# A two-layer decoder trunk: its opening and two of its norms computed in another way

## The diff under test

Four things change. (a) At the start, TensorE takes the memory's squares tile by tile, behind three products whose result is not used. (b) Panel 1 is transferred ahead of x; x's squares are added up on VectorE (`first_squares`), and the one product with ones that is left stands between the two layers of `memory_kv`, which waits for the scaled memory one tile at a time. (c) Norms 2 and 4 sum squares with the tokens on the partitions, in five columns (`token_norm_sums`), take root and reciprocal over 128x5, and spread the result over the partitions by six products with the identity; the scaling reads it from PSUM. (d) The single product of the second layer's inputs goes to other banks (4 and 5).

```diff
             panel(0)
+            panel(1)
             sp.dma_start(xT, x_in).then_inc(in_x, 16)
-            for i in range(1, 4):
-                panel(i)
+            panel(2)
+            panel(3)
...
+        BLOCKS = (0, P, 2 * P, 3 * P, TT_ - P)
+        SPREADS = ((0, 0, P), (1, P, 2 * P), (2, 2 * P, HALF), (2, HALF, 3 * P), (3, 3 * P, TP), (4, TP, TT_))
+        rms_t, rstd_t = rstd[:, 0:5], rstd[:, 8:13]
...
+        def idle_work(pe, b, n):
+            for _ in range(n):
+                pe.matmul(bank(b)[:, 0:256], ident, common_ap[:, 0:256], start=True, stop=True)
...
-            def square_sums(k):
-                pe.wait_ge(sq_ready, k + 1)
+            def first_norm_sums():
+                pe.wait_ge(dve_step, SQUARES_ADDED)
                 for half in range(2):
-                    last = mm(both(3)[:, half, :], ones, halves_of(sq[:, k % 2, :])[:, half, :],
-                              start=k == 0, stop=k == KT - 1)
+                    last = mm(both(3)[:, half, :], ones, halves_of(rstd)[:, half, :], start=True, stop=True)
                 last.then_inc(sq_used, 1)
...
+            def token_norm_sums(n):
+                pe.wait_ge(sq_added, 6 * n)
+                for ci, at in enumerate(BLOCKS):
+                    mm(bank(6)[:, ci:ci + 1], sq_sum[:, at:at + P], ones[:, 0:1], start=True, stop=True)
+                pe.wait_ge(sq_ready, (n + 1) * KT)
+                for ci, at in enumerate(BLOCKS):
+                    last = mm(bank(7)[:, ci:ci + 1], sq[:, 1, at:at + P], ones[:, 0:1], start=True, stop=True)
+                last.then_inc(sq_used, 1)
+                pe.wait_ge(dve_step, RSTD_READY[n])
+                for ci, lo, hi in SPREADS:
+                    half, at = lo // HALF, BLOCKS[ci]
+                    last = mm(both(3)[:, half, lo - HALF * half:hi - HALF * half],
+                              rstd_t[:, ci:ci + 1].to_broadcast([P, P]), ident[:, lo - at:hi - at], start=True, stop=True)
+                last.then_inc(pe_step, 1)
...
             def memory_sums():
                 pe.wait_ge(in_common, 16)
-                pe.wait_ge(mem_sq, KT)
+                idle_work(pe, 5, 3)
                 for k in range(KT):
+                    pe.wait_ge(mem_sq, k + 1)
                     last = mm(bank(0)[:, 0:MEM], ones, sqm[:, k, :], start=k == 0, stop=k == KT - 1)
...
             memory_sums()
-            for k in range(KT):
-                square_sums(k)
-            memory_kv()
+            memory_kv(0)
+            first_norm_sums()
+            memory_kv(1)
...
             def norm(n, gain):
+                if n in RSTD_READY:
+                    dve.wait_ge(sq_used, n + 1)
+                    own(dve.tensor_copy(rms_t, bank(6)[:, 0:5]))
+                    tt(rms_t, rms_t, bank(7)[:, 0:5], ALU.add).then_inc(dve_step, 1)
                 dve.wait_ge(std_ready, n + 1)
-                own(dve.reciprocal(rstd, rstd))
+                if n in RSTD_READY:
+                    dve.reciprocal(rstd_t, rms_t).then_inc(dve_step, 1)
+                    dve.wait_ge(pe_step, RSTD_SPREAD[n])
+                else:
+                    own(dve.reciprocal(rstd, rstd))
+                over = both(3) if n in RSTD_READY else halves_of(rstd)
                 for k in range(KT):
-                    stt(out=hT[:, k, :], in0=xT[:, k, :], scalar=gain[:, k:k + 1], in1=rstd, op0=ALU.mult,
-                        op1=ALU.mult).then_inc(h_ready, 1)
+                    stt(out=halves_of(hT[:, k, :]), in0=halves_of(xT[:, k, :]), scalar=gain[:, k:k + 1], in1=over,
+                        op0=ALU.mult, op1=ALU.mult).then_inc(h_ready, 1)
...
+            def first_squares():
+                for k in range(1, KT):
+                    dve.wait_ge(sq_ready, k + 1)
+                    if k > 1:
+                        dve.wait_ge(dve_step, k - 1)
+                    tt(rstd, rstd, sq[:, k % 2, :], ALU.add).then_inc(dve_step, 1)
             memory_kv()
+            first_squares()
             norm(0, C["g_mix"][:, 0, :])
```

More of the change, by code:

```diff
@@ L331, in build @@
         pe_step, dve_step = sem("pe_step"), sem("dve_step")
-        MEM_SS, VG_DONE, PKV_DONE, BA_DONE, GT_DONE, LENGTHS_DONE = 1, 2, 3, 4, 5, 6
-        GATE_PRE, GATES_READY, GEXP_PRE = 1, 2, 3
+        MEM_SS, VG_DONE, PKV_DONE = 1, 2, 3
+        BA_DONE, GT_DONE, LENGTHS_DONE = 5, 6, 7
+        RSTD_SPREAD = {2: 4, 4: 8}
+        SQUARES_ADDED, GATE_PRE, GATES_READY, GEXP_PRE = 7, 10, 11, 12
+        MS_READY, RSTD_READY = {2: 8, 4: 13}, {2: 9, 4: 14}
         pe_out = sem("pe_out")
@@ L539, in _ @@
                     sp.wait_ge(*read_out(ubase["gdn_in"] - 1, "c21"))
-                    sp.wait_ge(sq_used, KT + 2)
+                    sp.wait_ge(sq_used, 3)
                     sp.dma_start(mkv[1], mem_out[1]).then_inc(in_mkv1, 16)
@@ L1795, in single @@
                     for half in range(2):
-                        last = mm(both(3)[:, half, :], view(ring[slot], KT, 256)[:, k, 0:P], halves_of(hT[:, k, :])[:, half, :],
+                        last = mm(both(3 - l)[:, half, :], view(ring[slot], KT, 256)[:, k, 0:P], halves_of(hT[:, k, :])[:, half, :],
                                   start=k == 0, stop=k == KT - 1)
@@ L1876, in down @@
                                  TSUM[f"down{l}"] + 4 * c)
-                norm_sums(n)
+                token_norm_sums(n)
             def memory_sums():
                 pe.wait_ge(in_common, 16)
-                pe.wait_ge(mem_sq, KT)
+                idle_work(pe, 5, 3)
                 for k in range(KT):
+                    pe.wait_ge(mem_sq, k + 1)
                     last = mm(bank(0)[:, 0:MEM], ones, sqm[:, k, :], start=k == 0, stop=k == KT - 1)
                 last.then_inc(pe_step, 1)
[L1886 to L1891, removed]
-                        for k in range(KT):
[L1893 to L1901, removed]
@@ new lines, in memory_kv @@
+            def memory_kv(l):
+                pe.wait_ge(in_panel[2 * l], 16)
+                wk, wv = view(ring[2 * l], KT, MEM), view(ring[2 * l + 1], KT, MEM)
+                for hp in range(2):
+                    for k in range(KT):
+                        if hp == 0:
+                            pe.wait_ge(memn_ready, KT * l + k + 1)
+                        last = mm(bank(1 + 2 * l)[:, MEM * hp:MEM * (hp + 1)], wk[:, k, P * hp:P * (hp + 1)],
+                                  memn[:, l, k, :], start=k == 0, stop=k == KT - 1)
+                last.then_inc(pe_out, 1)
+                pe.wait_ge(in_panel[2 * l + 1], 16)
+                for m in range(2):
+                    for k in range(KT):
+                        last = mm(bank(2 + 2 * l)[:, MEM * m:MEM * (m + 1)], memn[:, l, k, P * m:P * (m + 1)],
+                                  wv[:, k, :], start=k == 0, stop=k == KT - 1)
+                last.then_inc(pe_out, 1)
@@ L1912, in scores @@
                         if l:
+                            pe.wait_ge(act_out, 2)
                             pe.wait_ge(in_mkv1, 16)
@@ L2028, in root @@
             def root(n):
-                act.wait_ge(sq_used, KT + n)
-                f(halves_of(rstd), both(3), ACT.Sqrt, bias=C["eps"], scale=1.0 / D).then_inc(std_ready, 1)
+                if n in RSTD_READY:
+                    act.wait_ge(dve_step, MS_READY[n])
+                    f(rms_t, rms_t, ACT.Sqrt, bias=C["eps"], scale=1.0 / D).then_inc(std_ready, 1)
+                else:
+                    act.wait_ge(sq_used, n + 1)
+                    f(halves_of(rstd), both(3), ACT.Sqrt, bias=C["eps"], scale=1.0 / D).then_inc(std_ready, 1)
             def first_norm():
@@ L2034, in first_norm @@
                 for k in range(KT):
[L2035 to L2038, removed]
+                    if k >= 3:
+                        act.wait_ge(dve_step, k - 2)
+                    f(sq[:, k % 2, :] if k else rstd, xT[:, k, :], ACT.Square).then_inc(sq_ready, 1)
             def square(n, k):
@@ L2084, in silu_gates, with inputs_out @@
                 f(c, c, ACT.Silu).then_inc(conv_done, 1)
-            def inputs_out(name, units, tile, pair, after_p1, after_p5, after):
+            def inputs_out(name, l, units, tile, pair, after_p1, after_p5, after):
                 act.wait_ge(pe_out, obase[name] + 1)
-                f(halves_of(tile), both(3), ACT.Copy).then_inc(act_out, 1)
+                f(halves_of(tile), both(3 - l), ACT.Copy).then_inc(act_out, 1)
                 for U in range(ubase[name], ubase[name] + units):
@@ L2139, in memory_norm, with memory_kv @@
                 f(rstdm, bank(0)[:, 0:MEM], ACT.Sqrt, bias=C["eps"], scale=1.0 / D).then_inc(mem_std, 1)
[L2141 to L2146, removed]
+            def memory_kv(l):
+                for half in range(2):
+                    act.wait_ge(pe_out, 2 * l + half + 1)
+                    f((mkv0, mkv1_tmp)[l][:, 512 * half:512 * (half + 1)], bank(1 + 2 * l + half), ACT.Copy)\
+                        .then_inc(memkv_ready, 1)
             def memory_attention(l):
```

(8 more changed lines are left out.)

## What the kernel has to compute

```python
mem_kv_p = [(rms_norm(mem_prompt, norm_mem_g[i]) @ w_mem_kv[i]).reshape(B, M, 2, XA_HEADS, XA_DIM)
            for i in range(DEPTH)]
...
for i in range(DEPTH):
    h = rms_norm(x, p['norm_mix_g'][i])
    proj = h @ (p['nsa_w_in'] if i % 2 == 0 else p['gdn_w_in'])[i // 2]
    ...
    x = x + jnp.concatenate([o_mix, o_mem], axis=-1) @ p['w_out'][i]
    h = rms_norm(x, p['norm_ffn_g'][i])
    x = x + jnp.square(jax.nn.relu(h @ p['w_up'][i])) @ p['w_down'][i]
y = rms_norm(x, p['final_norm_g'])
```

## The kernel as it stood

| quantity | value |
|---|---|
| time, median of 3 runs (lowest to highest) | 1996.64 us (1996.47 to 1998.94) |
| profiled execution, its own time | 2001.48 us |
| its span in the trace | 1999.7 us |
| mean granted TensorE clock | 0.981 |
| TensorE products busy | 1893.6 us, 95% |
| VectorE busy | 1049.5 us, 52% |
| ScalarE busy | 520.3 us, 26% |
| TensorE's share of the chain that ended last | 82% |

### Its profile

The page is one execution under the profiler, slowest core; times in us unless marked ns, Lnnn a source line. Parts: engine busy times, 40 slices in busy tenths (PEclk is TensorE's granted clock), DMA queues, the critical chain, the costliest instruction groups (busy, mean ns, idle before and its releaser), DMA issues.

```text
span 1999.7 us, 26775 instructions
## 1 busy us (share of the span) xinstructions
PE 1893.6 (95%) x10027; PEld 1522.5 (76%) x10027; DVE 1049.5 (52%) x2334; ACT 520.3 (26%) x1294; POOL 39.5 (2%) x48
## 2 busy tenths in 40 slices
PE   7999999998979999999989999899998999999997
PEld 6788555666758888888877787688876888888885
DVE  4441777655565444454446665456555544444444
ACT  2221777233312212100012523333341212210000
POOL 0000000000001000000010000000000000000001
PEclk9999999999989999999999999999998999999998
DMA  6532200566422222222233112100012122222211
GB/s 229 190 129 64 80 1 1 169 195 184 149 106 84 85 85 84 73 78 83 85 121 136 64 64 68 74 1 1 32 41 72 66 85 85 84 85 85 85 64 45
DMA packets 60801, 175.46 MB, mean 88 GB/s; under 512 B 6529, under 2 KB 39442, under 8 KB 47362
## 3 DMA queue, kind: packets, MB, share of 16 engines
q1 hardware_dynamic: 58050, 163.05, 24.4%
q0 software_dynamic: 2624, 10.70, 1.3%
HBM read 160.80 MB, written 12.93 MB: 87 GB/s over the span
## 4 chain that ended last, share of the span: by engine, by line
PE 82%; DVE 6%; SPq 5%; ACT 4%; issue 3%; DMA 1%; POOL 0%; DVEq 0%; POOLq 0%; ACTq 0%
PE psum L1818 58%; PE psum L1341 5%; SPq L492 3%; PE psum L758 2%; PE psum L902 2%; SPq L487 1%; PE psum L739 1%; ACT sbuf L802 1%; PE psum L721 1%; DVE sbuf L1677 1%; PE psum L1796 1%; PE psum L641 1%; PE psum L1899 1%; PE psum L1893 1%; PE psum L1931 1%
## 5 line engine op out<-in xcount | busy, mean ns | idle before, releaser
L1818 PE MATMUL psum<-sbuf 128*128 128x272 f32 x5152 | 1196.1, 393 | 4.5 <-ACT sbuf L2093 1.4
L1818 PEld LDWEIGHTS psum<-sbuf 128*128 128x128 f32 x5152 | 972.7, 190 | 215.6 <-issue 11.3
L1341 PE MATMUL psum<-sbuf 128*128 128x128 f32 (+3 forms) x1020 | 125.8, 279 | 12.4 <-DVE sbuf L1661 5.2
L1341 PEld LDWEIGHTS psum<-sbuf 128*128 128x128 f32 (+3 forms) x1020 | 118.7, 191 | 19.5 <-DVE sbuf L1661 6.0
L2043 ACT ACTIVATE sbuf<-sbuf 128x544 f32<-128x544 f32 x32 | 20.8, 651 | 396.9 <-DVE sbuf L2387 387.5
L902 PE MATMUL psum<-sbuf 128*128 128x256 f32 x448 | 106.7, 389 | 7.1 <-DMA sbuf<-in_pages 7.1
L2266 DVE TENSOR_TENSOR sbuf<-sbuf 128x512 f32<-128x512 f32 x92 | 63.4, 689 | 81.4 <-PE psum L1818 73.6
L902 PEld LDWEIGHTS psum<-sbuf 128*128 128x128 f32 x448 | 82.8, 190 | 24.0 <-DMA sbuf<-in_pages 8.1
L2270 DVE TENSOR_TENSOR sbuf<-sbuf 128x512 f32<-128x512 f32 x92 | 63.8, 693 | 52.2 <-PE psum L1818 50.5
L1520 ACT ACTIVATE sbuf<-psum 128x384 f32<-128x384 f32 (+2 forms) x84 | 40.2, 480 | 106.0 <-PE psum L1341 80.8
L2279 DVE TENSOR_TENSOR sbuf<-sbuf 128x512 f32<-128x512 f32 x92 | 63.1, 686 | 0.0
(11 more groups left out here) (390 smaller groups left out, 2026.9 us busy)
## 6 DMA issues: line engine op xcount, KB each, us to landing
sbuf<-in_w SPq DMA_DIRECT2D x100, 1024.0 KB, 4.9
sbuf<-in_pages SPq DMA_DIRECT2D x256, 128.0 KB, 2.4
sbuf<-in_mcache SPq DMA_DIRECT2D x2, 4096.0 KB, 15.4
sbuf<-in_win SPq DMA_DIRECT2D x8, 512.0 KB, 4.8
out_win_o<-sbuf POOLq DMA_DIRECT2D x8, 512.0 KB, 3.0
sbuf<-in_state SPq DMA_DIRECT2D x6, 512.0 KB, 5.7
out_state_s<-sbuf POOLq DMA_DIRECT2D x6, 512.0 KB, 3.1
sbuf<-in_x SPq DMA_DIRECT2D x1, 2176.0 KB, 11.9
```

The source lines that it names most:

```text
L1341: last = mm(bank(pair[x])[0:rows, width * (h - h0):width * (h - h0 + 1)], lhs(h), rhs(h), start=True, stop=True)
L1818: ins = mm(to, lhs(k), rhs(k), start=first and k == 0, stop=k == 3, skip_group_check=True)
```

## Expected

TensorE was taken to decide, behind a chain at the start and idle in the later norms. Start 7.8 plus norms 1.6 made 9.4 us, less 0.4 for the clock: 1987.6 us, range 1984.5 to 1991.5.

## On the chip

The edit hardly moved the run time (-0.25%).

| quantity | before | changed |
|---|---|---|
| median of 20 runs (lowest to highest) | 1996.75 us (1994.66 to 1999.56) | 1991.29 us (1987.43 to 2000.47) |
| mean of 20 runs | 1997.09 us | 1992.06 us |
| profiled execution, its own time | 2001.48 us | 2000.47 us |
| its span | 1999.7 us | 1998.7 us |
| mean granted TensorE clock | 0.981 | 0.975 |

The ratio is 0.9975, with a 95% interval of 0.9965 to 0.9984: 5.0 us less, between 3.2 and 7.0, where 9.0 were forecast. The times spread over 13 us where before's spread over 5. The profiled execution of the changed kernel is the longest of its 20, and that of before is above all 20 of its own, so the two are compared by stretches and not by their spans.

What follows compares the result with a forecast made beforehand.

Steps and rivals of the forecast that it cites:

- The start, 7.8 us earlier less 0.4 for the clock: Before the first layer product: sums following squares bring it from 51.44 to 43.7 us; 0.4 lost to a slower clock before the keys.
- 29.35 us: From first key product to first layer product: two blocks of 14.2 us with x's sums of 0.95 us between them.
- The norms, 1.6 us together: Later norms: five columns replace the 3.55 us reciprocal; 1 us less each time, minus 0.4 in the final norm.
- 1.0 less 0.4: Final norm: 1 us gained by the shorter reciprocal, 0.4 taken back by scalings out of PSUM.
- The rival that was named: A later transfer swallows the start's gain and each norm costs 1.5 us more than saved: 1999.6 us; chance of slower 0.03.

## Afterwards

### Why the prediction had the place of the gain right and its size wrong

**The measured outcome and its main cause.** The kernel became 5.0 us faster (ratio 0.9975, 0.9965 to 0.9984). The gain is that of the start: with the start's part of the change alone the median fell from 1997.24 to 1989.94 us, and the first layer product began 6.5 to 7.8 us earlier in seven profiles with this start (43.64 to 44.95, mean 44.3, against 51.44). What made it 5.0 and not 9.0 is in part TensorE's clock in work that the change left alone. In the profiled execution the clock fell to its lower level (1.2 GHz, a granted clock of 0.50) 2.4 us into the narrow products of the prompt's compression, which stand behind a wait of 0.75 us; they took 11.66 instead of 7.33 us, and with what followed 6.4 us were lost. Idle time of TensorE there can cause such a fall: with that wait lengthened to 3.36 us the same products took 13.89 us and the median was 2004.40 us; with the same delay filled by idle products up to the last 0.51 us they took 7.33 us and the median was 1992.56 us. That the wait of 0.75 us alone caused it in the profiled execution is not shown: four other profiles with that wait kept the full clock.

**The start, 7.8 us earlier less 0.4 for the clock.** The order of the work came out as said, and the size nearly, by terms that missed both ways. The prediction let three idle products warm TensorE, so that the memory sums would end near 11.5 us and the key products begin near 14.3. In the profiled execution the sums came up to speed only at 11.8 us, took 5.90 us and ended at 13.3, and the key products began at 16.2. Over the seven profiles with the same three products the sums ended at 10.4 to 13.3 us (mean 11.5) and the key products began at 13.4 to 16.2 (mean 14.4): the forecast holds on average, and how near one execution comes to it is luck. From there to the first layer product the sum had 29.35 us and 0.4 for the clock. It took 28.7 us in the two profiles whose clock stayed up, and 30.4 in the five in which it fell around the end of the wait of nearly 3 us ahead of the key products (their first block took 8.8 instead of 7.2 us: 1.7 us where the prediction had 0.4). Taken over seven profiles the start gained 7.1 us against 7.4 forecast; in the profiled one 6.5.

The Trainium skill, "TensorE: Matmul & The Clock Gate", Part 1, says that the throttled clock is the default, released by activity, and that the window in which activity is watched runs free and does not reset when a kernel starts, so that the point of the change varies from run to run. The traces agree: behind the same three idle products, begun at 3.6 to 3.7 us, the records came up to speed between 6.5 and 11.8 us.

**The norms, 1.6 us together.** The final norm gained 0.57 us up to its first scaling in the profiled execution, and 0.27 to 1.50 (mean 0.9) in eight profiles with this norm; 0.6 was forecast (1.0 less 0.4). Spreading took the forecast 1.6 us at full clock (1.54) and up to 2.77 where the clock had fallen; scaling out of PSUM cost nothing (5.62 against 5.66 us for eight), where the prediction had 0.4. In the norm ahead of the second mixer the first scaling came 1.08 us earlier in the profiled execution, but the products that follow it ran at half clock for longer or shorter: from the last residual addition to the first unit it took 16.6 to 18.2 us in the eight profiles (mean 17.0), against 16.95 and 18.16 in the two with this norm as before. No gain shows there, where 1.0 was forecast. With the norms' part alone the median was 0.8 us lower, with an interval (0.9982 to 1.0002) that includes no change.

**The step that failed.** The sum had no term for TensorE's clock in the work that the change left alone: it put nothing, without a reason, for the 988 us between the first layer product and the norm ahead of the second mixer. From the first layer product to the last residual addition of the first layer this work took 988.4 us in before's profile. With the clock up in the compression it took 986.0 us with the norms' part alone, 983.5 with the start's part alone, 988.1 in a later profile of the changed kernel, and 983.2 and 986.6 with the wait filled. With the clock down in the compression it took 996.2 us in the changed kernel's first profile and 996.4 with five idle products. Before's trace had the signs: 64 narrow products behind a wait, and granted clocks under 1 in several later windows. The rival that was named, a transfer at its own time swallowing the gain, does not show: the wait for the cache's pages ahead of TensorE was 8.1 us in the changed kernel's profile against 7.1 before, but 3.4 to 8.1 (mean 6.0) in eight profiles with the earlier start, and 4.1 with the norms' part alone.

**How far this accounts for the missing 4 us.** Four of the 20 times were above 1996 us, the profiled one among them. Without these four the mean is 1990.4 instead of 1992.06: they make up 1.6 us. Their mean granted clocks are low (0.974 to 0.977; the other 16 have 0.977 to 0.982), but where the clock fell in the three without a profile is not known. Start and norms as measured account for about 1 us, nearly all of it the norm ahead of the second mixer. The remaining 1.4 us are open. Two things are seen to vary from execution to execution in work that no kernel here changed. The stretch behind the compression, to the last residual addition of the first layer, took 846.5 to 854.2 us in the ten profiles. Of that 10 to 20 us were lost to the lower clock (an estimate: half of the time at 0.50), and 3.4 to 8.1 us were the wait for the cache's pages; the rest was the same within 4 us. On another occasion the changed kernel's median was 1989.30 us against 1997.29, 8 us faster. The two intervals (0.9965 to 0.9984, 0.9946 to 0.9973) overlap.

**What stays open.** In the two profiles without the earlier start the compression ran at full clock. Whether the earlier start makes the fall likelier or only met it was not tried. Filling the 0.75 us wait gave ten times without an upper group (1987.69 to 1992.15), too few to show that it prevents the fall at this length; five times of the changed kernel beside them had no upper group either.

### What to carry to other kernels

A gain that is read from the start of a chain has to be carried through stages with waits and narrow products, where TensorE's clock can give it back, and through waits for transfers that differ from one execution to the next; list them, and give the forecast's range a term for each. Look at the granted clock by windows before blaming an engine: a group of products that takes longer with the same shapes and the same order, in a window whose granted clock is lower, is the clock. Read one stretch in several profiles before calling its length an effect of the change: here the same work differed by 8 us between profiles. Where a wait ahead of narrow products can't be removed, idle products in it are cheap to try; behind such products a further idle wait can lose what they won.

### What the runs showed of the hardware

Idle time alone cost half the clock: 64 records with 66 columns took 7.33 us after idle products (granted clock 1.00) and 13.89 us after 3.36 us of idle time (0.50), from the same start, and the clock did not recover within them. With a wait of 0.75 us ahead of them it fell in two profiles, 2.4 us after they had begun, and stayed up in four. Idle products at the start did not settle when the clock rose: behind the same three, the sums took 3.73 us after a wait of 0.09 us, 5.33 after one of 0.01, 3.94 after one of 0.37 and 5.90 after one of 0.79. VectorE scaled 128x544 tiles with one operand in PSUM as fast as from SBUF (5.62 and 5.66 us for eight).
